# An encoder layer: where the state-space output tiles are built, and by which engine

## The diff under test

- GpSimd builds no `Z`. VectorE builds both directions, real and imaginary part in one operation of 1024 elements (three operations instead of six of 512), with a third plane in `pw` that holds the negated imaginary powers. Forward `Z` has one buffer, backward `Z` two. `Z_AT` names the unit for each of the 16 builds.
- The chunks stand at the units of `CHUNK_AT`; their products go in the order of four column tiles by two row tiles, two banks.
- The gates GA 1 and GA 2 are copied out of PSUM, and their sigmoid is taken in SBUF at units 48 and 49.
- TensorE gets products that nothing reads (`keep_busy`): 26 around the first transposes, 21 around the last router step.
- The lag products stand ahead of the transposes of `V`; `V` is rebuilt when the transposes are done.
- `dist` and `dsk` are loaded at unit 35; five expert units are loaded from unit 92 on.
- The last part of the new x is added, turned and copied in halves, the copies on two engines.

```diff
-C0 = 51
+
+CHUNK_AT = [51, 53, 56, 58, 60, 62, 64, 66]
+
+Z_AT = {48: (0, 0), 49: (1, 0), 53: (1, 1), 54: (0, 1), 55: (1, 2), 57: (0, 2), 58: (1, 3), 59: (0, 3), 60: (1, 4),
+        61: (0, 4), 62: (1, 5), 63: (0, 5), 64: (1, 6), 65: (0, 6), 66: (1, 7), 67: (0, 7)}
...
+EARLY = 92
...
+        Z0 = at("Z0", "A2", 0, [P, 2, STEPS, PC, GP])
+        Z1 = [at("Z1a", "A2", 4 * K1, [P, 2, STEPS, PC, GP]), at("Z1b", "A4", 4 * K1, [P, 2, STEPS, PC, GP])]
...
-        def z_build(e, link, d, ch, tmp):
-
+        def z_build(e, link, d, ch):
+
+            zt = Z1[ch % 2] if d else Z0
             dj = d * PAIRS + PC * ch
-
-            def powers(ri):
-                k0, dk = (1, 1) if d == 0 else (8, -1)
-                return view(pw, (k0 * 2 + ri) * GRP + dj, [[1, PC], [dk * 2 * GRP, STEPS], [0, GP]])
-
-            def coef(ri):
-                return view(c_in, ri * GRP * GP + dj * GP, [[GP, PC], [0, STEPS], [1, GP]])
-
-            def out(ri):
-                return view(Z[d], ri * PC * P, [[P, PC], [GP, STEPS], [1, GP]])
-            t0 = view(tmp, 0, [[P, PC], [GP, STEPS], [1, GP]])
-            cmul(e, link, out(0), out(1), powers(0), powers(1), coef(0), coef(1), t0, neg=True
-                 ).then_inc(z_ready[d], 1)
+            k0, step = (1, PC * GP) if d == 0 else (1, -PC * GP)
+            s0 = 0 if d == 0 else (STEPS - 1) * PC * GP
+
+            def powers(plane, stride):
+                return view(pw, (plane * 2 * NPC + d * NPC + ch) * PW1 + k0 * PC,
+                            [[stride * 2 * NPC * PW1, 2], [PC, STEPS], [1, PC], [0, GP]])
+
+            def coef(ri, stride):
+                return view(c_in, ri * GRP * GP + dj * GP, [[stride * GRP * GP, 2], [0, STEPS], [GP, PC], [1, GP]])
+            out = view(zt, s0, [[STEPS * PC * GP, 2], [step, STEPS], [GP, PC], [1, GP]])
+            link(e.tensor_tensor(out, powers(0, 0), coef(0, 1), ALU.mult))
+            link(e.tensor_tensor(ztmp, powers(1, 1), coef(1, -1), ALU.mult))
+            e.tensor_tensor(out, out, ztmp, ALU.add).then_inc(z_ready[d], 1)
             link.own(z_ready[d])
...
-                if n == 5:
+                if n == 35:
+                    sp.wait_ge(rows_turned, NA + 1)
                     sp.dma_start(dist[:], io["dist"]).then_inc(late_load, 16)
...
+                if 0 <= n - EARLY < 5:
+                    if n == EARLY:
+                        sp.wait_ge(m_ready, 4)
+                    sp.dma_start(buf[n - EARLY][:], source(0, n - EARLY)).then_inc(landed2[n - EARLY], 16)
...
             def turn_new_x(f):
-                evacuated(pe, B_OUT + f)
+                if f < 3:
+                    evacuated(pe, B_OUT + f)
                 if f:
                     pe.wait_ge(xnT_ready, f)
-                for k in range(4):
-                    for tt in range(TT):
+                for tt in range(TT):
+                    if f == 3:
+                        pe.wait_ge(xn_last, tt + 1)
+                    for k in range(4):
                         ins = nc.tensor.transpose(view(mis, k * S + tt * P, [[1, P]]),
                                                   xn[:, tt, (4 * f + k) * P:(4 * f + k + 1) * P], ident[:])
                 ins.then_inc(xn_turned, 1)
...
+            def keep_busy(times, bank):
+
+                for _ in range(times):
+                    mm(acc[:, bank, 0:P], ident[:], ident[:], start=True, stop=True, skip_group_check=True)
...
             pe.wait_ge(c_load, 32)
+            keep_busy(17, 3)
             turn_x(0)
             turn_x(1)
+            keep_busy(9, 3)
...
                     pe.wait_ge(v_ready[d], ch + 1)
+                    for ri in range(2):
+                        for j in range(PC):
+                            ins = mm(view(mis, 1024 + 256, [[1, P]], 32 * j, 32),
+                                     view(cbd[d], (ri * PC + j) * 32, [[1, 32]]), V[d][:, ri, j],
+                                     start=ri == 0, stop=ri == 1)
+                    ins.then_inc(lag_done, 1)
                     if i:
                         pe.wait_ge(wt_ready, i)
                     for ri in range(2):
                         for j in range(PC):
                             ins = nc.tensor.transpose(view(mis, (ri * PC + j) * P, [[1, P]]), V[d][:, ri, j], ident[:])
                     ins.then_inc(v_turned, 1)
-                    for ri in range(2):
-                        for j in range(PC):
-                            ins = mm(view(mis, 1024 + 256, [[1, P]], 32 * j, 32),
-                                     view(cbd[d], (ri * PC + j) * 32, [[1, 32]]), V[d][:, ri, j],
-                                     start=ri == 0, stop=ri == 1)
-                    ins.then_inc(lag_done, 1)
...
-                ch, odd = divmod(n - C0, 2)
-                if 0 <= ch < NPC and not odd:
+                if n in CHUNK_AT:
+                    ch = CHUNK_AT.index(n)
                     pe.wait_ge(t_in[ch % 2], 16 * STEPS * (ch // 2 + 1))
                     for d in range(2):
                         pe.wait_ge(z_ready[d], ch + 1)
                     if ch == 0:
                         pe.wait_ge(scan_done, 1)
-                        pe.wait_ge(o_ready, 1)
+                        pe.wait_ge(o_ready, 2)
                     else:
                         pe.wait_ge(yr_out, ch)
                     for r in range(2):
                         for t in range(4):
-                            mm(view(mis, P * r, [[1, P]], 32 * t, 32), U[:, 2 * PC * ch + 4 * r + t], Tm[ch % 2][:, 4 * r + t],
+                            mm(view(mis, 512 * r, [[1, P]], 32 * t, 32), U[:, 2 * PC * ch + 2 * t + r], Tm[ch % 2][:, 2 * t + r],
                                start=True, stop=False)
-                        for d in range(2):
-                            for ri in range(2):
+                    for d in range(2):
+                        z = Z1[ch % 2] if d else Z0
+                        for ri in range(2):
+                            for r in range(2):
                                 for t in range(4):
-                                    j, g2 = 2 * r + t // 2, t % 2
-                                    ins = mm(view(mis, P * r, [[1, P]], 32 * t, 32),
-                                             view(H, d * (HD + 64) + PAIRS * ri + PC * ch + j, [[64, CHUNKS]], 64 * g2, 64),
-                                             view(Z[d], (ri * PC + j) * P, [[1, P]], 64 * g2, 64),
+                                    ins = mm(view(mis, 512 * r, [[1, P]], 32 * t, 32),
+                                             view(H, d * (HD + 64) + PAIRS * ri + PC * ch + t, [[64, CHUNKS]], 64 * r, 64),
+                                             view(z, ri * PC * P + t * GP, [[PC * GP, STEPS], [1, GP]], 64 * r, 64),
                                              start=False, stop=d == 1 and ri == 1)
                     ins.then_inc(out_done, 1)
-                ch, odd = divmod(n - C0 - 1, 2)
-                if 0 <= ch < NPC and not odd:
+                if n - 1 in CHUNK_AT:
+                    ch = CHUNK_AT.index(n - 1)
                     pe.wait_ge(yr_out, ch + 1)
                     if ch == 0:
                         pe.wait_ge(o_ready, 1)
                     else:
                         pe.wait_ge(y_out, ch)
                     for r in range(2):
-                        ins = nc.tensor.transpose(view(mis, 512 + P * r, [[1, P]]), yr[:, P * r:P * r + P], ident[:])
+                        ins = nc.tensor.transpose(view(mis, 1024 + P * r, [[1, P]]), yr[:, P * r:P * r + P], ident[:])
                     ins.then_inc(y_turned, 1)
...
+            spare = 2 * ((B_OUT + 2) % 2)
+            evacuated(pe, B_OUT + 2)
+            keep_busy(4, spare)
             turn_new_x(3)
+            keep_busy(3, spare)
             router_logits(3)
+            keep_busy(14, spare)
...
-                        ins = a(gA[:, f], acc_of(b), ACT.Sigmoid)
+                        ins = a(gA[:, f], acc_of(b), ACT.Copy if f in (1, 2) else ACT.Sigmoid)
...
+                if n in (48, 49):
+                    a(gA[:, n - 47], gA[:, n - 47], ACT.Sigmoid)
...
-                        a(xnT[:, 4 * f:4 * f + 4], view(mis, 0, [[1, 4 * S]]), ACT.Copy).then_inc(xnT_ready, 1)
+                        nk = 4 if f < 3 else 2
+                        a(xnT[:, 4 * f:4 * f + nk], view(mis, 0, [[1, nk * S]]), ACT.Copy).then_inc(xnT_ready, 1)
...
+                        if f < 3:
+                            xv = xn[:, :, 512 * f:512 * f + 512]
+                            tt_(xv, view(acc, 1024 * (b % 2), [[512, 2], [1, 512]]), xv, ALU.add
+                                ).then_inc(acc_free[b % 2], 1)
+                            own(acc_free[b % 2], b // 2 + 1)
+                        else:
+                            for tt in range(TT):
+                                xv = xn[:, tt, 512 * f:512 * f + 512]
+                                tt_(xv, acc[:, 2 * (b % 2) + tt], xv, ALU.add).then_inc(xn_last, 1)
```

(80 more changed lines are left out.)

40 lines of the change are left out of this document (13 added, 27 removed).

## The computation

```python
h = rmsnorm(x) @ w_in                        # q | k | v | u | gate_A | gate_B
a_out = diff_attention(q, k, v, ...) @ w_attn_up
y = y_f + y_b + d * u                        # y_f = Re(C_f h_f), y_b = Re(C_b h_b)
b_out = (gelu(y) * sigmoid(gelu(y) @ w_glu)) @ w_ssm_up
x = x + (sigmoid(g_a) * a_out + sigmoid(g_b) * b_out) @ w_out
x = x + hier_moe(rmsnorm(x), ...)            # 16 experts, top 1 of 4 groups, top 2 of 4 in it
```

## Baseline

| what | us |
|---|---|
| time, median of three runs | 1636.54 |
| the profiled execution, its span | 1638.29, 1636.1 |
| TensorE, VectorE, ScalarE, GpSimd busy | 1524.2, 639.4, 379.2, 293.0 |
| last product of the mixer's units ends | about 701.8 |
| first expert product begins | 721.04 |
| eight transposes of x at 14.51 us, and at 28.52 us | 1.95, 0.87 |
| products of one chunk (436.0 to 438.8), its two transposes (428.6) | 2.8, 0.4 |

### One profiled run, no edit

The page is one execution under the profiler, slowest core; times in us unless marked ns, Lnnn a source line. Parts: engine busy times, 40 slices in busy tenths (PEclk is TensorE's granted clock), DMA queues, the critical chain, the costliest instruction groups (busy, mean ns, idle before and its releaser), DMA issues.

```text
span 1636.1 us, 20423 instructions
## 1 busy us (share of the span) xinstructions
PE 1524.2 (93%) x8346; PEld 859.9 (53%) x8346; DVE 639.4 (39%) x678; ACT 379.2 (23%) x455; POOL 293.0 (18%) x257
## 2 busy tenths in 40 slices
PE   6999999999999999989999998988988988989986
PEld 5977778778777988853433433323323323224221
DVE  6769784887996574330121111201210110111111
ACT  6445555664225544301000000000000000000000
POOL 0467848825761000000000000000000000000000
PEclk9999999999999999989999999999999999999999
DMA  8694447346666665799999999999999999999998
GB/s 297 202 210 129 130 131 191 117 138 186 193 187 199 199 222 180 309 381 414 427 426 427 427 427 428 426 428 427 427 428 427 428 427 427 428 427 428 427 427 331
DMA packets 156630, 527.30 MB, mean 322 GB/s; under 512 B 42624, under 2 KB 53504, under 8 KB 107920
## 3 DMA queue, kind: packets, MB, share of 16 engines
q1 hardware_dynamic: 156560, 526.33, 83.6%
HBM read 521.05 MB, written 5.18 MB: 322 GB/s over the span
## 4 chain that ended last, share of the span: by engine, by line
PE 62%; DMA 21%; DVE 11%; ACT 3%; SPq 2%; issue 1%; DVEq 0%; ACTq 0%
DMA buf<-in_w 20%; PE acc L907 17%; PE acc L901 9%; PE acc L575 8%; PE acc L577 8%; PE acc L576 8%; PE mis L831 4%; DVE wlo L1248 3%; PE acc L859 3%; ACT whi L988 1%; ACT sc L1073 1%; PE mis L672 1%; DMA raw<-in_w_in 1%; SPq L457 1%; SPq L508 1%
## 5 line engine op out<-in xcount | busy, mean ns | idle before, releaser
L907 PE MATMUL acc<-buf,gT 128*64 128x512 f32 x2048 | 473.8, 599 | 34.9 <-DMA buf<-in_w 34.4
L907 PEld LDWEIGHTS acc<-buf,gT 128*64 128x64 f32 x2048 | 134.1, 136 | 357.5 <-issue 245.5
L1248 DVE TENSOR_TENSOR wlo<-raw,whi 128x2048 fp32r<-128x2048 f32 x100 | 247.3, 2473 | 158.5 <-ACT whi L988 157.3
L988 ACT ACTIVATE whi<-raw 128x2048 fp32r<-128x2048 f32 x100 | 191.9, 1919 | 288.1 <-PE acc L577 273.6
L901 PE MATMUL acc<-buf,hT 128*64 128x512 f32 x928 | 211.0, 597 | 21.8 <-DMA buf<-in_w 12.9
L575 PE MATMUL acc<-whi,xh 128*128 128x512 f32 x448 | 179.3, 400 | 0.0
L576 PE MATMUL acc<-wlo,xh 128*128 128x512 f32 x448 | 175.3, 391 | 0.0
L577 PE MATMUL acc<-whi,xl 128*128 128x512 f32 x448 | 175.2, 391 | 0.0
L901 PEld LDWEIGHTS acc<-buf,hT 128*64 128x64 f32 x928 | 66.0, 136 | 147.0 <-issue 107.7
L1608 DVE TENSOR_TENSOR hid<-sgm,acc 128x512 f32<-128x512 f32 x16 | 11.0, 688 | 325.3 <-PE acc L907 325.3
L1585 DVE TENSOR_TENSOR xo<-acc,xo 128x1024 f32<-128x1024 f32 x60 | 73.5, 1225 | 141.1 <-PE acc L859 141.1
(11 more groups left out here) (286 smaller groups left out, 1741.0 us busy)
## 6 DMA issues: line engine op xcount, KB each, us to landing
buf<-in_w SPq DMA_DIRECT2D x380, 1024.0 KB, 26.0
raw<-in_w_in SPq DMA_DIRECT2D x64, 1024.0 KB, 5.6
raw<-in_w_out SPq DMA_DIRECT2D x16, 1024.0 KB, 5.0
raw<-in_w_attn_up SPq DMA_DIRECT2D x8, 1024.0 KB, 6.0
raw<-in_w_ssm_up SPq DMA_DIRECT2D x8, 1024.0 KB, 5.1
Tm<-lag_scratch SPq DMA_DIRECT2D x64, 64.0 KB, 4.6
raw<-in_w_glu SPq DMA_DIRECT2D x4, 1024.0 KB, 5.0
extra<-in_w SPq DMA_DIRECT2D x4, 1024.0 KB, 14.4
```

The costliest lines, as they stand in the source:

```text
L907: ins = mm(acc[64 * h:64 * h + 64, int(w == "w3")], gT[:, 2 * k + i, SLOTS * e2:SLOTS * e2 + SLOTS], b[:, 1024 * i + 512 * h:1024 * i + 51 ...
L988: a(whi[:, n % SPL], raw[:, n % RAW], ACT.Copy).then_inc(hi_ready, 1)
L1248: tt_(wlo[:, n % SPL], raw[:, n % RAW], whi[:, n % SPL].bitcast(F32), ALU.subtract).then_inc(lo_ready, 1)
```

## Forecast, written ahead of the run

The end follows the expert weights' stream at 423 GB/s, so the mixer's end counts. Gains of 9 + 2.5 + 2 + 3 = 16.5 us, less 0.5, take 1636.5 to 1620.5 us; range 1612 to 1630.

## Measured

Faster: a run takes 1.3% less time than it did.

The kernel after took 1614.03 us (median of four, 1612.51 to 1614.73), the kernel before 1635.6 us (median of four, 1630.42 to 1637.72). The ratio is 0.9872, 95% interval 0.9854 to 0.9891: 1.3% faster, 21.6 us by the medians. The profiled executions took 1612.51 and 1638.29 us, with spans of 1610.7 and 1636.1. Those spans lie 25.4 us apart, more than the medians do, as the profiled execution of before was slower than all four timed ones.

The account below looks back on a forecast made before the run.

Parts of the forecast that it names:

- the first step: Chunk stage: VectorE, stretched by GpSimd's Z, sets the pace; building both directions itself gains 9 us over seven chunk periods.
- the second step: Chunk stage: row and column tiles running eight at once may give a little more, which VectorE then hides; no size.
- The period: Chunk stage: the chain of waits repeating every 15.5 us falls to 14.2 us of VectorE work, gate product included.
- Softmax stage: Softmax stage: a table load of 1.28 us leaves the chain, and one like it near 345 us; 2.5 us.
- Start: Kernel start: first eight transposes take 0.87 us instead of 1.95, the first unit about 1 us less; 2 us.
- Router and stream: Behind the last unit: experts start 3 to 4 us earlier, half reaches the stream; 3 us with early weight loads.
- The five early weight loads: Expert weight stream: five weight loads issued early give 1 us more.
- The danger that was named: Last chunk at unit 66: y's store and reload stalls TensorE before GLU, VectorE falls behind; 1643 us, slower given 0.05.

Follow-up runs that it names:

- two backward Z: The kernel after with VectorE building the backward Z of the first two chunks only, the six later chunks reusing these; 1609.47 us in the one run.

## Review

### Why the prediction was right, and where its steps missed

The forecast was 1620.5 us (16 us faster), in a range of 1612 to 1630; measured were 1614.03 and 21.6 us. Direction and range held. Of its terms, several were off, and the largest came out near its forecast by luck. (The mixer's weights come in 100 units; stretches of the profiled executions are given by unit. The profiled pair lies 25.4 us apart.)

The main cause of the measured outcome is the chunk stage, where the output tiles Z of the state-space layer are built and used (in eight chunks, each with its own products on TensorE): 182.9 us before and 172.7 after, from unit 52 to unit 79, 10.2 us. Two parts of the change make it, and the second pays only with the first.

The first part is that GpSimd no longer builds half of Z. For most of this stage VectorE was full before, because GpSimd built its half at the same time: VectorE's operation of 512 elements took 1.5 to 1.67 us beside GpSimd and 0.69 alone. With GpSimd's builds cut from eight to one in the kernel before (and the waits for them, nothing else) the stage fell to 175.9 us. With VectorE building both halves, in six undisturbed operations of 1.23 us for a chunk, and the products of a chunk still run four tiles at a time, it was 178.2 us: 4.8 us gained. The second part is the order of those products, eight tiles at a time: from 178.2 to 172.7 us, 5.4 us, and 5.6 us of the time. Put alone into the kernel before it took nothing off (184.8 us against 182.9, and a time of 1637.5 against 1635.84), as TensorE only waited longer for VectorE.

The prediction gave 9 us to the first part, for seven periods of one chunk each, and said that eight tiles "may give a little more, which VectorE then hides". The mechanism of the first step was right: VectorE was in the chain, and GpSimd stretched it. Its size was wrong, and so was the second step: 4.8 and 5.4 us, so that 10.2 near 9 is two errors that cancel. Relieving VectorE can give no more than TensorE's idle time, which was 6.7 us over units 52 to 72 before. With four tiles 0.3 us of it is left, so TensorE sets the pace, and shorter products were not hidden. The period was off too: with a gate product in it it went from 15.5 only to 15.2 us, not 14.2, as one VectorE instruction per chunk takes 0.8 us longer beside the new chunk products, and the pauses between twelve operations (0.4 us in all) were not counted; without a gate product it went from 15.1 to 13.9. VectorE still costs something after the change: leaving six of its eight backward builds out took another 4.1 us off the stage, down to TensorE's 13.3 us a period.

The order of the products in the V stage stood in the sum with nothing. The lag products (small products on the V tiles) moved ahead of the transposes of V were worth about 3 us: the same products of one unit take TensorE 1.94 us in the new order and 2.18 in the old, with no idle time in either. From unit 20 to unit 34 it is 109.7 us before, 107.1 after, and 109.8 in the kernel after with the old order put back. Why the order costs that is open.

Softmax stage: the forecast was 2.5 us for two table loads that leave the chain, and 5.3 were seen between the profiled pair. With the two gates' sigmoids put back the two units that they stand in grew by 1.1 and 1.3 us and the stage by 1.8, so the term had about the right size. Most of the rest is not the change but the profiled execution of before: TensorE's granted clock fell to 0.57 in 350 to 358 us, behind idle time, and units 48 to 52 took 26.1 us. In a kernel with the same gates, where the clock stayed at 1.00, they took 23.1, as after. That is 2.9 us, and the profiled pair lies 3.8 us further apart than the medians.

Start: 2 us were forecast, as products that nothing reads would make the first transposes faster, and the pair shows 2.9 (70.5 to 67.6 us for units 0 to 12). The transposes did get faster, 1.91 us for 16 instead of 3.65, but TensorE then waits for VectorE's part of x: its first products of the mixer begin at 19.58 us with the unread products and at 19.74 without. Without them the kernel after took 67.9 us for units 0 to 12, so they gave 0.2 us, and the kernel before with eight tiles, which has none of them, took 67.8. The step had the overlap wrong, and what it forecast came from elsewhere: in before this stretch varies from 67.8 to 70.5 us between kernels that are alike there.

Router and stream: "half of the 3 to 4 us reaches the stream" was wrong. The step from unit 99 to the first expert product shortened by 4.1 us and all of it reached the end: from the first expert product to the end it was 914.3 to 915.7 us in all eight traces. Our reading is that the ring of buffers can only move on when products free it; in before the queue of the weight loads waits 426 us in all for expert products to do so. Of the 4.1 us, 0.9 come from the last part of x going in halves: from the mixer's last product to the last router products it is 3.7 us in before and the two kernels made from it, and 2.8 in after and the four made from it. The router products give 1.6 (3.6 to 1.96 us), which the unread products don't explain, as it is 1.96 us without them too, and in one of the kernels made from before. The gather gives 1.5 (5.5 to 4.0 us), and there the unread products count: without them it takes 5.95 us, with the granted clock at 0.66 instead of 1.00, and the whole time grows by 3.0 us, 2.2 of them in this step. They are no guarantee: in two kernels that have them the clock fell here too, and the gather took 5.34 and 5.56 us. The five early weight loads (1 us forecast) show nothing of their own: 914.9 against 915.1 us behind the first expert product. They were not tried alone.

The danger that was named, a stall of TensorE ahead of the GLU products because the last chunk comes a unit later, did not come: from unit 72 to unit 79 it is 39.3 us (39.7 before), with TensorE idle for under 0.1.

### What to carry to other kernels

An engine off the critical path can set the pace of one that is on it: compare the shortest and the median duration of the same instruction (0.69 and 1.5 us here) before you call a helper engine's work free, and then ask whether fewer, larger operations on one engine beat two engines in each other's way. A change that shortens the engine that waits gives nothing, and can cost, until the engine it waits for has been relieved; the same change may be worth 5 us afterwards. In turn, what relieving the full engine can give is capped by the idle time of the next one (6.7 us here), and should be read off before a gain is added up. Profile both kernels unit by unit, and hold the ledger against the timed medians: single executions differed by the granted clock at places that had not changed (2.9 us at one of them).

### What the runs showed that was not expected

The new mapping of the products of a chunk (the two row halves of the array write to two different banks of PSUM) slows two other engines while it runs. In after, at 425.4 us, GpSimd idle:

```profile
424.22 3.11 DVE L1290 TENSOR_TENSOR wlo<-raw,whi 128x2048 fp32r<-128x2048 f32 x1
...
425.43 2.78 ACT L1024 ACTIVATE whi<-raw 128x2048 fp32r<-128x2048 f32 x1 [3.79 <-PE acc L595]
...
426.36 0.85 PE L756 MATMUL mis<-Z1b,H 64*32 64x128 f32 x32
```

VectorE's subtraction takes 3.11 us and ScalarE's copy 2.78; without such products beside them, and with GpSimd idle, they take 2.29 and 1.91. The same 0.6 to 0.9 us stands on nearly every VectorE or ScalarE instruction of some length that overlaps those products, in after, in after with four tiles and with two backward Z, and in before with eight tiles, so with the new and with the old layout of Z. In before and in before with only one backward Z built, which have the old mapping, the same instructions beside the products keep 2.29 (at 435.87 us, products from 435.93) and 1.95 to 2.0. In after seven of VectorE's instructions between units 48 and 72 are stretched so, by 5.5 us together, and VectorE is the full engine in part of that. The Trainium skill, "SBUF — State Buffer", section "SBUF: two separate sides", says that TensorE, ScalarE and VectorE's own pair of ports never wait on anyone; these instructions did get longer, with GpSimd idle, so here the measurement decides. What they wait for was not tried.

The times of before spread over 9 us (1630.42 to 1639.22 in 24 timed runs), those of after over 2.2 (four runs). Idle times of TensorE behind which its granted clock falls in some executions and not in others fit that; it was not shown run by run.
